# FF1's blocks of products turned by VectorE between strips of 32 partitions, in place of TensorE transposes through PSUM

## The edit

A block of products is turned in SBUF by 16 VectorE transposes. Each takes 32 partitions by 256 elements, turns every 32 by 32 piece of them, and writes to 32 partitions of a third part of the staging buffer (`prod_T`, 512 KB, not in use in FF1 so far). They stand in VectorE's program in four groups of four, behind the fourth to the seventh subtraction of a weight tile. ScalarE rounds the block in one instruction of 1024 elements instead of two of 512, now behind its tenth rounding of a weight tile; VectorE splits it in one instead of two. TensorE's program loses the transposes and their two waits; its last four tiles of the first down row wait for the last split by a semaphore of its own. `tp_bank` keeps the other transposes in the PSUM banks that they had.

```diff
+        prod_T = stage[:, 2]
...
-            def ff1_turn(j):
-
-                pe.wait_ge(gemm_free[1], G_FF1 + 1 + j)
-                for f in range(2):
-                    pe.wait_ge(tp_free, F_FF1 + f - 1 + 2 * j)
-                    for k in range(2):
-                        for t in range(TOK):
-                            c = 2 * f + k
-                            mm = pe.transpose(ps[:, 4 + f, k * SEQ + t * P:k * SEQ + (t + 1) * P],
-                                              prod_s[:, t, c * P:(c + 1) * P], ident[:])
-                    mm.then_inc(tp_ready, 1)
...
-                ff_tiles(T_FF1, 16 * j, 0, 0, 4)
-                ff1_turn(j - 1)
-                ff_tiles(T_FF1, 16 * j, 0, 4, 8)
+                ff_tiles(T_FF1, 16 * j, 0, 0, 8)
...
-            rows_tiles(T_DN1, 0, A, DN_TILES, 0, 4, pair(0))
-            ff1_turn(FB - 1)
-            rows_tiles(T_DN1, 0, A, DN_TILES, 4, 20, pair(0))
-            pe.wait_ge(tp_free, F_XT3)
+            rows_tiles(T_DN1, 0, A, DN_TILES, 0, 20, pair(0))
+            pe.wait_ge(turn_split, FB)
...
             def turn_hi(j):
-                for f in range(2):
-                    act.wait_ge(tp_ready, F_FF1 + f + 1 + 2 * j)
-                    act.activation(aT_hi_flat[:, bass.ts(2 * j + f, 2 * SEQ)], ps[:, 4 + f, :], ACT.Copy).then_inc(tp_hi, 1)
+                act.wait_ge(turned, j + 1)
+                act.activation(aT_hi_flat[:, bass.ts(j, 4 * SEQ)], prod_T.rearrange("p c s -> p (c s)"),
+                               ACT.Copy).then_inc(turn_rounded, 1)
...
-                hi_tiles(T_FF1, 16 * j, 0, 7)
+                hi_tiles(T_FF1, 16 * j, 0, 9)
                 turn_hi(j - 1)
-                hi_tiles(T_FF1, 16 * j, 7, 11)
+                hi_tiles(T_FF1, 16 * j, 9, 11)
...
+            def turn_strips(dst, src, lo, hi):
+
+                for n in range(lo, hi):
+                    i, q = divmod(n, 4)
+                    strip = src[32 * i:32 * (i + 1)].rearrange("p t (c q b) -> p t c q b", q=4, b=32)[:, :, :, q, :]
+                    ins = dve.transpose(dst[32 * q:32 * (q + 1)].rearrange("p c (t i a) -> p t c i a", t=TOK, i=4)[:, :, :, i, :],
+                                        strip)
+                return ins
...
             def turn_lo(j):
-                for f in range(2):
-                    dve.wait_ge(tp_hi, F_FF1 + f + 1 + 2 * j)
-                    dve.tensor_tensor(aT_lo_flat[:, bass.ts(2 * j + f, 2 * SEQ)], ps[:, 4 + f, :],
-                                      aT_hi_flat[:, bass.ts(2 * j + f, 2 * SEQ)].bitcast(F32),
-                                      ALU.subtract).then_inc(tp_free, 1)
+                dve.wait_ge(turn_rounded, j + 1)
+                dve.tensor_tensor(aT_lo_flat[:, bass.ts(j, 4 * SEQ)], prod_T.rearrange("p c s -> p (c s)"),
+                                  aT_hi_flat[:, bass.ts(j, 4 * SEQ)].bitcast(F32),
+                                  ALU.subtract).then_inc(turn_split, 1)
 
             with dve.Fori(1, FB) as j:
                 lo_tiles(T_FF1, 16 * j, 0, 3)
                 product(j - 1)
-                lo_tiles(T_FF1, 16 * j, 3, 7)
+                for n in range(4):
+                    lo_tiles(T_FF1, 16 * j, 3 + n, 4 + n)
+                    if n == 0:
+                        dve.wait_ge(gemm_free[1], G_FF1 + j)
+                    ins = turn_strips(prod_T, prod_s, 4 * n, 4 * n + 4)
+                ins.then_inc(turned, 1)
+                lo_tiles(T_FF1, 16 * j, 7, 11)
                 turn_lo(j - 1)
-                lo_tiles(T_FF1, 16 * j, 7, 16)
+                lo_tiles(T_FF1, 16 * j, 11, 16)
```

More of the change, by code:

```diff
@@ L120, with tp_bank @@
 F_XT1, F_LAT, F_MIX1, F_XT2, F_FF1 = 0, 8, 13, 21, 29
-F_XT3 = F_FF1 + 2 * FB
+F_XT3 = F_FF1
 F_MIX2, F_XT4 = F_XT3 + 8, F_XT3 + 16
+def tp_bank(F):
+    return 4 + (F + (2 if F >= F_XT3 else 0)) % 4
 GAINS = [("pre_mix_norm", KD), ("q_norm", QC), ("kv_norm", KVC), ("conv_b", CC), ("conv_ln_g", CC),
@@ L258, in build @@
             sem("aT_hi_ready"), sem("aT_ready"), sem("conv2_step"))
+        turned, turn_rounded, turn_split = sem("turned"), sem("turn_rounded"), sem("turn_split")
         gl_mm, gl_act, gl_dve = sem("gl_mm"), sem("gl_act"), sem("gl_dve")
@@ L532, in fill @@
                     for t in range(TOK):
-                        mm = pe.transpose(ps[:, 4 + F % 4, k * SEQ + t * P:k * SEQ + (t + 1) * P],
+                        mm = pe.transpose(ps[:, tp_bank(F), k * SEQ + t * P:k * SEQ + (t + 1) * P],
                                           src[:, t, (2 * n + k) * P:(2 * n + k + 1) * P], ident[:])
@@ L1159, in fill_hi @@
                 act.wait_ge(tp_ready, F + 1)
-                b = 4 + F % 4
+                b = tp_bank(F)
                 for i in range(2):
@@ L1435, in _ @@
             done[0] = T_DN1
-            hi_upto(T_DN1 + 7)
+            hi_upto(T_DN1 + 9)
             turn_hi(FB - 1)
@@ L1584, in _ @@
                     n = g - 2 - (MIX_FILL - 80)
-                    split_copy(F_MIX2 + n, 4 + n, 4 + (F_MIX2 + n) % 4, T_IN2 + 77 + n)
+                    split_copy(F_MIX2 + n, 4 + n, tp_bank(F_MIX2 + n), T_IN2 + 77 + n)
                 if g == 3:
@@ L2051, in _ @@
             product(FB - 1)
-            lo_upto(T_DN1 + 7)
+            for n in range(4):
+                lo_upto(T_DN1 + 4 + n)
+                if n == 0:
+                    dve.wait_ge(gemm_free[1], G_FF1 + FB)
+                ins = turn_strips(prod_T, prod_s, 4 * n, 4 * n + 4)
+            ins.then_inc(turned, 1)
+            lo_upto(T_DN1 + 11)
             turn_lo(FB - 1)
@@ L2220, in _ @@
                     n = g - 2 - (MIX_FILL - 80)
-                    split_rest(F_MIX2 + n, 4 + n, 4 + (F_MIX2 + n) % 4)
+                    split_rest(F_MIX2 + n, 4 + n, tp_bank(F_MIX2 + n))
                 i = (g - 3) // 2
```

## The computation

```python
D_MODEL = 2048
SEQ = 256
D_FF = ((8 * D_MODEL // 3 + 255) // 256) * 256      # 5632

hf = rmsnorm(x, pre_ffn_norm[l])
ff = (jax.nn.silu(hf @ w_gate[l]) * (hf @ w_up[l])) @ w_down[l]
x = x + rmsnorm(ff, post_ffn_norm[l])
```

## Baseline

| | |
|---|---|
| time, median of 3 runs | 2205.62 us (2204.74 to 2207.62) |
| the profiled execution's own time | 2204.96 us |
| its span in the trace | 2202.9 us |
| TensorE matmuls (PE) busy | 2182.1 us (99%) |
| VectorE (DVE) busy | 1289.6 us (59%) |
| ScalarE (ACT) busy | 1110.1 us (50%) |
| DMA, mean over the span | 178 GB/s |
| granted TensorE clock, mean | 0.997 of full speed |
| transposes of FF1, first and last start | 414.4 and 859.5 us, 88 in all |

### Its profile

The page is one execution under the profiler, slowest core; times in us unless marked ns, Lnnn a source line. Parts: engine busy times, 40 slices in busy tenths (PEclk is TensorE's granted clock), DMA queues, the critical chain, the costliest instruction groups (busy, mean ns, idle before and its releaser), DMA issues.

```text
span 2202.9 us, 28878 instructions
## 1 busy us (share of the span) xinstructions
PE 2182.1 (99%) x10184; PEld 1822.5 (83%) x10184; DVE 1289.6 (59%) x1661; ACT 1110.1 (50%) x1461; POOL 50.2 (2%) x59
## 2 busy tenths in 40 slices
PE   9999999999999999999999999999999999999999
PEld 7897888888888888888888878888888888888887
DVE  5898956554445454444556557565656656565443
ACT  6556655444444444444366436555656566553342
POOL 1000000000000000000000032000000000000000
PEclk9999999999999999999999999999999999999999
DMA  7664344666556666555454544455565555556554
GB/s 229 190 183 157 129 143 144 200 191 190 186 189 189 190 189 209 192 191 194 164 159 156 173 122 143 151 174 190 176 195 172 190 183 189 190 170 209 192 192 162
DMA packets 216369, 393.11 MB, mean 178 GB/s; under 512 B 13695, under 2 KB 58313, under 8 KB 216043
## 3 DMA queue, kind: packets, MB, share of 16 engines
q1 hardware_dynamic: 216123, 391.13, 55.0%
q10 hardware_dynamic: 176, 1.06, 0.2%
HBM read 390.04 MB, written 2.10 MB: 178 GB/s over the span
## 4 chain that ended last, share of the span: by engine, by line
PE 95%; DVE 3%; ACT 1%; SPq 1%; issue 0%; DMA 0%; DVEq 0%; ACTq 0%
PE ps L517 30%; PE ps L519 29%; PE ps L518 29%; DVE w_lo L1715 1%; PE ps L1095 1%; PE ps L533 1%; DVE cv L1815 0%; PE ps L553 0%; PE ps L813 0%; PE ps L923 0%; PE ps L942 0%; DVE fac L2115 0%; PE ps L760 0%; PE ps L655 0%; PE ps L1027 0%
## 5 line engine op out<-in xcount | busy, mean ns | idle before, releaser
L1715 DVE TENSOR_TENSOR w_lo<-raw,w_hi 128x1024 fp32r<-128x1024 f32 (+2 forms) x761 | 899.6, 1189 | 784.7 <-ACT w_hi L1139 781.0
L1139 ACT ACTIVATE w_hi<-raw 128x1024 fp32r<-128x1024 f32 (+2 forms) x761 | 778.7, 1030 | 741.1 <-PE ps L519 710.2
L517 PE MATMUL ps<-w_hi,hT_hi 128*128 128x512 f32 (+2 forms) x2208 | 865.4, 392 | 7.8 <-DVE hT_lo L1741 3.8
L519 PE MATMUL ps<-w_hi,hT_lo 128*128 128x512 f32 (+2 forms) x2208 | 854.2, 387 | 0.0
L518 PE MATMUL ps<-w_lo,hT_hi 128*128 128x512 f32 (+2 forms) x2208 | 853.5, 387 | 0.0
L517 PEld LDWEIGHTS ps<-w_hi,hT_hi 128*128 128x128 f32 x2208 | 415.9, 188 | 89.7 <-issue 8.1
L519 PEld LDWEIGHTS ps<-w_hi,hT_lo 128*128 128x128 f32 x2208 | 415.6, 188 | 80.0
L518 PEld LDWEIGHTS ps<-w_lo,hT_hi 128*128 128x128 f32 x2208 | 416.2, 188 | 75.6
L517 PE MATMUL ps<-w_hi,aT_hi 128*128 128x512 f32 x704 | 274.0, 389 | 0.0
L519 PE MATMUL ps<-w_hi,aT_lo 128*128 128x512 f32 x704 | 273.9, 389 | 0.0
L518 PE MATMUL ps<-w_lo,aT_hi 128*128 128x512 f32 x704 | 273.9, 389 | 0.0
(11 more groups left out here) (267 smaller groups left out, 1013.4 us busy)
## 6 DMA issues: line engine op xcount, KB each, us to landing
raw<-in_w_up SPq DMA_DIRECT2D x264, 512.0 KB, 4.1
raw<-in_w_down SPq DMA_DIRECT2D x160, 512.0 KB, 4.3
raw<-in_w_gate SPq DMA_DIRECT2D x88, 512.0 KB, 4.3
raw<-in_w_in SPq DMA_DIRECT2D x80, 464.0 KB, 3.4
raw<-in_w_out SPq DMA_DIRECT2D x64, 512.0 KB, 3.7
raw<-in_w_in SPq DMA_DIRECT2D x64, 256.0 KB, 3.1
raw<-in_w_in SPq DMA_DIRECT2D x24, 448.0 KB, 3.4
raw<-in_w_down SPq DMA_DIRECT2D x32, 256.0 KB, 3.0
```

Source lines behind the costliest of these rows:

```text
L517: pe.matmul(o, xh, wh, start=first, stop=False)
L519: mm = pe.matmul(o, xl, wh, start=False, stop=last)
L1139: act.activation(w_hi[:, s, :kc, :width], raw[:, s, :kc, :width], ACT.Copy).then_inc(hi_ready, 1)
L1715: dve.tensor_tensor(w_lo[:, s, :kc, :width], raw[:, s, :kc, :width], w_hi[:, s, :kc, :width].bitcast(F32), ALU.subtract).then_inc(lo_ready, 1)
```

## Timing with the edit

Run time stayed within half a per cent, down by 0.40%.

The changed kernel takes 2198.65 us (median of 6 runs, 2193.16 to 2200.40), the kernel before 2206.85 us beside it (6 runs). The ratio is 0.9960, with a 95% interval from 0.9951 to 0.9970: 8 us faster, give or take 2. The profiled execution took 2200.25 us, its span is 2197.8 us against 2202.9.

A forecast was written before the change was run, and what follows sets the result against it. The prediction took TensorE to bound FF1, with VectorE's added work fitting into its waiting. Removing eight transposes, 0.89 us a block or 9.8 us in 11 blocks, from 2205.6 us gave 2195.8 us, range 2192.5 to 2204.

The forecast's parts named there:

- The rival: FF1: a strip takes 0.81 us, the eighth tile comes 1.6 us late a block; about 2213 us; slower given 0.17.
- 4.8 us to spare at the eighth tile: FF1 block: VectorE has the eighth weight tile ready at 462.2 us, TensorE begins it at 467.0.
- up to 0.71 us a strip: FF1: the longest a VectorE strip may take before TensorE waits; a strip was priced at 0.41 us.
- the sum: Whole kernel: 2205.6 us less 9.8 for the TensorE transposes in 11 FF1 blocks, giving 2195.8.

## Review

### Why the prediction was right, and where it was off

The main cause is that the eight transposes of each block leave the program of TensorE, which bounds FF1: ten of its eleven blocks went from 444.37 to 435.27 us. With eight transposes a block put back as work that nobody reads they took 444.36 us again, and with VectorE's strips left out they took the same 435.27.

- **TensorE bounds FF1, so what leaves its program shortens the time.** Right. It is busy all through these ten blocks, before and after, at its full clock. That ScalarE waits for TensorE does not stand in the rows that the prediction named for it; the page of the kernel before has it, 710 of the 741 us that ScalarE is idle before its rounding.
- **The transposes cost 0.89 us a block, 9.8 us in all.** Right: 0.91 us a block, 10.0 us in eleven. One lasts 272 ns by the trace, but they overlap; what counted was the distance between the matmuls on either side, 1.57 us where three paces of TensorE are 0.68.
- **A strip, one of the 16 VectorE transposes a block, costs what a plain instruction of 256 elements costs, 0.41 us.** Nearly: 0.436 us, and 0.445 from strip to strip (1.78 for four), so that the 16 took 7.1 us a block and not 6.6. The rival, in which a piece is filled and drained without overlap and a strip takes 0.81 us, did not happen. The Trainium skill, "Vector Engine (DVE) Microarchitecture Reference", section 3.8, says of the array that turns 32 by 32 pieces that it is pipelined to one element a cycle and lane; the trace agrees so far as a strip takes 7% longer than an elementwise instruction of the same length.
- **VectorE's work fits, with 4.8 us to spare at the eighth tile, and up to 0.71 us a strip.** Right, with 4.2 us to spare, as the strips were longer. With every strip done twice the splits of the seventh and the eighth weight tile came too late, TensorE waited for both in every block, and the kernel took 2242.4 us, 37 more than before. VectorE was busy 74% of that stretch. What it may take on is set by how far the weight split runs ahead of TensorE, up to four tiles, and not by the idle share of the page. The four buffers that set this are those of `w_hi` and `w_lo`, which TensorE frees; a buffer of `raw`, other than said ahead of the prediction, is filled again as soon as VectorE has subtracted the tile in it.
- **The rounding and splitting of the block fall into idle time.** Right: in the block looked at ScalarE rounds for 1.04 us and is idle for 0.71 us behind it, VectorE splits for 1.22 us and is idle for 1.52 us behind it.
- **2195.8 us in all.** The range held the 2198.65 us. The gain was 9.8 us by the sum and 8.2 between the medians, with an interval from 6.6 to 10.8, where FF1 gave 10.0; and the kernel before took 2206.85 us beside it, 1.2 more than the sum started from. What the sum put at nothing without saying so is all that lies outside FF1. In the profiled execution about 5 us were lost there. Of these 3.4 came ahead of the first product, where the change edits nothing: a wait at the very start was 1.7 us longer, and stretches at a lower clock cost up to 1.7 us more. In the kernels with the transposes put back, the strips left out and the strips doubled, which are the same up to there, the first product began at 405.25, 404.91 and 402.56 us, against 407.12 in the changed kernel and 403.71 before, so a few us there come and go without the change. Behind the last product 1.5 us were lost where stretches at a lower clock cost up to 3.4 us more; the cause of these falls stays open. With the strips left out the gain was 8.9 us between medians, so VectorE's new work did not show as the reason; whether there is a shortfall beyond the runs' spread (7 us for the changed kernel) was not settled.

The Trainium skill, "VectorE: DVE Perf Modes", section "Rules for kernel authors", advises TensorE for a full transpose where PSUM will do as destination. By the time of the turning alone the trace agrees: 0.91 us a block on TensorE, 7.1 us in 16 strips on VectorE. The measurement decides otherwise for this kernel, because the 0.91 us lay on the path and the 7.1 us did not.

### What to carry to other kernels

Work that took 0.91 us on the engine that bounds cost the kernel nothing that shows as 7.1 us on an engine that waits, because its output still came in time. The price of work on the engine that bounds is read from the distance of the neighbours on either side and not from the durations of its own instructions. Whether it fits on the other engine is worked out at the next deadline: when the helper's output is due, how far ahead the buffers let it run, and what stands in front of it in program order. Spread it in groups between the pieces that the bounding engine needs, as here four strips behind each split, and count from the last of them; the idle share would have allowed twice the strips, which made the kernel 1.7% slower than before the change.

### What the runs showed of the hardware that was not expected

A short wait of TensorE can cost more than itself. In the kernel with every strip done twice waits of 0.74 and 1.88 us in the first block were followed by 3.6 us at a granted clock of 0.55, and the block was 1.6 us longer than the next, which had waits of the same length and no fall. In the kernel before and in the changed kernel, where TensorE does not wait in these blocks, the clock stayed at 1.00 in all ten. In the changed kernel a fall also followed a wait at the very start, on TensorE's timeline:

```profile
21.46 0.60 PE L539 MATMUL ps<-ident,x_sb 128*128 128x128 f32 x4
25.11 0.50 PE L523 MATMUL ps<-w_hi,hT_hi 128*128 128x512 f32 x1 [3.05 <-DVE hT_lo L1731]
...
26.16 0.63 PE L523 MATMUL ps<-w_hi,hT_hi 128*128 128x512 f32 x1
26.59 0.63 PE L524 MATMUL ps<-w_lo,hT_hi 128*128 128x512 f32 x1
```

After 3.05 us of waiting the matmuls follow each other at 0.43 us, not 0.227. VectorE's named instruction is only the last link; ScalarE had waited 5.42 us for a weight tile ahead of it. In the kernel before the same wait was 1.38 us, and no fall followed:

```profile
23.89 0.50 PE L517 MATMUL ps<-w_hi,hT_hi 128*128 128x512 f32 x1 [1.38 <-DVE hT_lo L1741]
24.23 0.40 PE L518 MATMUL ps<-w_lo,hT_hi 128*128 128x512 f32 x1
```

The length of one wait does not tell whether the clock falls: after 2.42 us at this place in the kernel without strips it did not, after 0.74 and 1.88 us with the strips doubled it did in seven blocks of ten. In the five profiled executions, each of another kernel, the falls outside FF1 lie in part at other places, and together they are of the size of what a change of 0.4% is worth.
